# A two-block transformer kernel in fp32: the head norms' sum of squares as two one-pass products of a split operand

### What is the reference?

```python
def _rmsnorm(x, g):
    xf = x.astype(jnp.float32)
    y = xf * lax.rsqrt(jnp.mean(jnp.square(xf), axis=-1, keepdims=True) + EPS)
    return (y * g.astype(jnp.float32)).astype(x.dtype)
...
    for l in range(DEPTH):
        h = _rmsnorm(x, g_mix[l])
        proj = h @ w_in[l]
...
        y_b = _neighbourhood_attn(_rmsnorm(bq, na_qn[l]), _rmsnorm(bk, na_kn[l]), bv, na_rpb[l])
...
        cq = _partial_rope(_rmsnorm(cq, dil_qn[l]), cos, sin)
        ck = _partial_rope(_rmsnorm(ck, dil_kn[l]), cos, sin)
...
        dq = _partial_rope(_rmsnorm(dq, swa_qn[l]), cos, sin)
        dk = _partial_rope(_rmsnorm(dk, swa_kn[l]), cos, sin)
```

### Which lines change?

For each of the six head norms of both layers, ScalarE squares the tile a second time into a rounded fp32r copy, VectorE subtracts that from the fp32 squares, and TensorE multiplies the rounded part and the remaining part by a rounded matrix of ones, in two one-pass products summed in one bank. Before its products TensorE waits for VectorE's subtraction (`s_sqlo`); before, it waited for ScalarE's square (`s_sq`). The subtraction of parts 0 to 3 stands in VectorE's program just ahead of the `flatten` of that part, that of part 4 ahead of the peaks of the first head pair, that of part 5 behind the `flatten` of part 4. The parts lie in tiles that hold other data only later.

```diff
+        def square_parts(p):
+            w = 512 if p < 5 else 256
+            return [v[:, 2 * (p % 2):2 * (p % 2) + 2, :].rearrange("p c t -> p (c t)")[:, 0:w] for v in (br_hi, br_lo)]
...
+            def norm_split(l, p):
+                if p == 0 and l == 0:
+                    pe.wait_ge(s_headr, 1)
+                hi, lo = square_parts(p)
+                n("sq", 1)
+                pe.wait_ge(s_sqlo, 6 * l + p + 1)
+                pe.wait_ge(s_flat, n("norm"))
+                if n("mod"):
+                    pe.wait_ge(s_modout, n("mod"))
+                w = 512 if p < 5 else 256
+                pe.matmul(stat[:, 0:w], heads_r[:, :], hi, start=True, stop=False)
+                pe.matmul(stat[:, 0:w], heads_r[:, :], lo, start=False, stop=True).then_inc(s_sum, 1)
+                n("sum", 1)
                 n("norm", 1)
...
                     if name == "nav":
-                        norm(norm_heads(l, 0))
+                        norm_split(l, 0)
                     if name == "dilq":
-                        norm(norm_heads(l, 1))
+                        norm_split(l, 1)
                         flip(l, 0)
                         flip(l, 1)
...
+            def round_square(l, p):
+                act.activation(square_parts(p)[0], head_tiles(p), ACT.Square).then_inc(s_sqhi, 1)
...
+                if l == 0:
+                    act.wait_ge(s_shared, 16)
+                    copy(heads_r[:, :], heads).then_inc(s_headr, 1)
...
                         if name == of:
                             act.wait_ge(s_accfree, ph.t0 + ph.tiles)
                             squares(norm_heads(l, p))
+                            round_square(l, p)
...
+            def square_rest(l, p):
+                hi, lo = square_parts(p)
+                w = 512 if p < 5 else 256
+                dve.wait_ge(s_sqhi, 6 * l + p + 1)
+                dve.tensor_tensor(lo, sq[:, n("chunk") % 2, 0:w], f32(hi), ALU.subtract).then_inc(s_sqlo, 1)
...
                     part = {"nav": 0, "dilq": 1, "dilv": 2, "swq": 3}.get(name)
                     if part is not None:
+                        square_rest(l, part)
                         flatten(norm_heads(l, part))
                     rest_next(nm + name, 0, None)
...
+                square_rest(l, 4)
                 head_peaks(0, pairs[0])
                 flatten(norm_heads(l, 4))
+                square_rest(l, 5)
                 rest_next(nm + "swkv", 0, None)
```

More of the change, by code:

```diff
@@ L450, in build @@
         warm = sb("warm", [P, 1])
+        heads_r = sb("heads_r", [P, P], F32R)
         cond = sb("cond", [P, DC, 32])
@@ L589, in build @@
         s_plain = sem("s_plain")
+        s_headr = sem("s_headr")
+        s_sqhi = sem("s_sqhi")
+        s_sqlo = sem("s_sqlo")
         s_roped = sem("s_roped")
@@ L1056, in norm @@
                 n("norm", 1)
+            def norm_split(l, p):
[11 more added lines that the diff above has]
+                n("sum", 1)
+                n("norm", 1)
             def norm_half(spec):
@@ L1361, in _ @@
                     if name == "dilv":
-                        norm(norm_heads(l, 2))
+                        norm_split(l, 2)
                         flip(l, 2)
@@ L1365, in _ @@
                     if name == "swq":
-                        norm(norm_heads(l, 3))
+                        norm_split(l, 3)
                     if name in ("nav", "dilv"):
@@ L1385, in _ @@
                 ins.then_inc(s_acc, 1)
-                norm(norm_heads(l, 4))
+                norm_split(l, 4)
                 for tok in range(2):
@@ L1389, in _ @@
                            lambda w, s, k: w[:, s, k * 256 + P:k * 256 + 256], ph.s0 % 2, P)
-                norm(norm_heads(l, 5))
+                norm_split(l, 5)
                 gates_ = gates_block1(0)
@@ L1943, in _ @@
                             squares(norm_heads(l, 5), [(s_accfree, ph.t0 + 1)])
+                            round_square(l, 5)
                             take_root(norm_heads(l, 4))
```

### What does the profiler show before the change?

One profiled execution on the slowest core, in us unless ns is written; L12 is line 12 of the kernel. 1 busy time (PEld: TensorE's weight loads), 2 busy tenths in 40 slices (PEclk: granted clock), 3 DMA queues, 4 the chain that ended last, 5 costly groups with the idle time before them and its releaser, 6 DMA issues.

```text
span 2567.9 us, 44654 instructions
## 1 busy us (share of the span) xinstructions
PE 2509.4 (98%) x18176; PEld 2219.6 (86%) x18176; DVE 1672.8 (65%) x2408; ACT 1303.1 (51%) x2102; POOL 111.9 (4%) x127
## 2 busy tenths in 40 slices
PE   7999999999999999999999999999999999999999
PEld 7998999899899888888877787888888888877999
DVE  6888786797887667365536577355576365556656
ACT  5554664455465566273336467254366263455443
POOL 3001100000100000000031000000000000030000
PEclk9999999999999999999999999999999999999999
DMA  8456767545775646354334345545346444454673
GB/s 241 140 157 197 192 181 209 181 144 159 211 201 159 201 132 173 116 142 129 104 75 148 116 130 160 145 119 145 113 123 177 117 141 123 126 142 141 188 210 112
DMA packets 613986, 392.75 MB, mean 153 GB/s; under 512 B 47879, under 2 KB 609525, under 8 KB 613684
## 3 DMA queue, kind: packets, MB, share of 16 engines
q1 hardware_dynamic: 610740, 383.14, 52.5%
q0 software_dynamic: 2176, 5.86, 1.0%
q10 hardware_dynamic: 896, 1.31, 0.2%
HBM read 389.22 MB, written 1.05 MB: 152 GB/s over the span
## 4 chain that ended last, share of the span: by engine, by line
PE 84%; DVE 7%; ACT 4%; DVEq 2%; issue 1%; DMA 1%; POOL 1%; ACTq 0%; SPq 0%
PE acc L1113 11%; PE acc L1115 11%; PE acc L1114 11%; PE scores L1113 6%; PE scores L1115 5%; PE scores L1114 5%; PE scores L1176 4%; PE scores L1178 3%; PE scores L1177 3%; PE acc L1176 3%; PE acc L1178 3%; PE acc L1177 3%; DVEq L2221 2%; DVE hf L2319 1%; DVE wlo L2239 1%
## 5 line engine op out<-in xcount | busy, mean ns | idle before, releaser
L1649 ACT ACTIVATE whi<-raw 128x2048 fp32r<-128x2048 f32 (+2 forms) x355 | 570.0, 1611 | 681.5 <-PE scores L1178 191.6
L2239 DVE TENSOR_TENSOR wlo<-raw,whi 128x2048 fp32r<-128x2048 f32 (+2 forms) x297 | 610.4, 2055 | 164.6 <-ACT whi L1649 161.8
L1113 PE MATMUL acc<-h,whi 128*128 128x512 f32 (+1 forms) x988 | 355.1, 359 | 7.2 <-DVE wlo L2239 2.9
L1114 PE MATMUL acc<-h,whi 128*128 128x512 f32 (+1 forms) x988 | 352.4, 357 | 0.0
L1115 PE MATMUL acc<-h,wlo 128*128 128x512 f32 (+1 forms) x988 | 352.4, 357 | 0.0
L1113 PE MATMUL acc<-h_hi,whi 128*128 128x256 f32 x1056 | 300.6, 285 | 2.5 <-DVE wlo L2239 2.2
L1114 PE MATMUL acc<-h_lo,whi 128*128 128x256 f32 x1056 | 295.0, 279 | 0.0
L1115 PE MATMUL acc<-h_hi,wlo 128*128 128x256 f32 x1056 | 294.8, 279 | 0.0
L1113 PE MATMUL scores<-h,whi 128*128 128x512 f32 (+1 forms) x608 | 219.8, 361 | 0.8 <-DVE wlo L2239 0.7
L1113 PEld LDWEIGHTS acc<-h,whi 128*128 128x128 f32 x988 | 186.2, 188 | 39.2 <-DVE wlo L2239 5.1
L1115 PE MATMUL scores<-h,wlo 128*128 128x512 f32 (+1 forms) x608 | 219.0, 360 | 0.0
(11 more groups left out here) (416 smaller groups left out, 5436.1 us busy)
## 6 DMA issues: line engine op xcount, KB each, us to landing
raw<-in_ffn_w_in_dram SPq DMA_DIRECT2D x176, 512.0 KB, 5.4
raw<-in_w_mod_dram SPq DMA_DIRECT2D x72, 1024.0 KB, 5.1
raw<-in_w_in_dram SPq DMA_DIRECT2D x62, 1024.0 KB, 5.1
raw<-in_w_up_dram SPq DMA_DIRECT2D x88, 512.0 KB, 5.1
raw<-in_ffn_w_out_dram SPq DMA_DIRECT2D x64, 704.0 KB, 4.6
raw<-in_w_down_dram SPq DMA_DIRECT2D x32, 704.0 KB, 4.5
raw<-in_w_out_dram SPq DMA_DIRECT2D x16, 1024.0 KB, 6.1
raw<-in_w_branch_dram SPq DMA_DIRECT2D x16, 512.0 KB, 6.0
```

What stands on the lines that cost most here:

```text
L1113: pe.matmul(bank, wh, hi[:, c0 + k, 0:width], start=(k == 0), stop=False)
L1114: pe.matmul(bank, wh, lo[:, c0 + k, 0:width], start=False, stop=False)
L1649: return act.activation(out_, in_, ACT.Copy, **kw)
L2239: dve.tensor_tensor(wlo[:, s % 2, 0:el], raw[:, slot, 0:el], f32(whi[:, s % 2, 0:el]), ALU.subtract).then_inc(s_lo, 1)
```

### How long did it take before?

| what | value |
|---|---|
| time, median of 3 runs | 2574.27 us (2573.2 to 2575.53) |
| the profiled execution's own time | 2569.73 us |
| its span | 2567.9 us |
| TensorE matmul busy | 2509.4 us (98%) |
| VectorE busy | 1672.8 us (65%) |
| ScalarE busy | 1303.1 us (51%) |
| chain that ended last, by engine | TensorE 84%, VectorE 7%, ScalarE 4% |
| one-pass product, mostly 512 columns (L1114, `acc<-h,whi`) | mean 357 ns |

### What happened to the run time?

Change in run time: +0.78%.

| | before | after |
|---|---|---|
| time, median of 6 runs | 2574.9 us (2572.15 to 2576.55) | 2593.91 us (2591.56 to 2595.54) |
| ratio of the times, 95% interval | 1 | 1.0078 (1.0068 to 1.0088) |
| the profiled execution's own time; its span | 2569.73 us; 2567.9 us | 2593.9 us; 2592.1 us |

The changed kernel is slower by 0.78%, about 20 us. The two spans differ by 24.2 us, more than the times, because the execution of before that was profiled was about 5 us under its median; a stop later in the program that only the trace of after has is told under what stays open.

A forecast was written before the change was run, and what follows sets the result against it. TensorE, busy 98% of the span, was taken to set the time. Stalls of about 8 us per layer, 16 in all, less 5 saved, gave net plus 11 us: 2585 us, range 2576 to 2592.

The forecast's parts named there:

- TensorE, bound at 98%, would come to wait for VectorE: At the head norms, products now wait for VectorE's subtraction; before, the square was ready a unit earlier and VectorE could be late.
- The waits: TensorE standing at the head norms for VectorE's subtractions: about 8 us for each layer, 16 in all.
- 3 us at the first norm of a layer: Part 0: VectorE comes straight from its convolution taps, then subtracts, so TensorE stands about 3 us.
- 3.6 at the third: Part 2: VectorE arrives at 68.70 us, dilk ended by 66.33; 2.4 + 0.6 + 0.6, about 3.6 us.
- At the second, 1 to 2 us: Part 1: VectorE arrives at 55.49 us, partly hidden by the first stall; 1 to 2 us, an estimate.
- The saving: Two one-pass products for each fp32 sum save at most about 0.47 us, half for part 5; about 5 us over both layers.
- about 8 us for each layer, 16 in all; less 5 saved, net plus 11 us: Sum over both layers: TensorE's stalls at the norms minus the cheaper products, with little later idle time to give it back.
- The strongest way to the other side: VectorE and weight loads run ahead after the first stall, later stalls vanish, weight waits shrink: about 2570 us; faster, chance 0.07.

### Why was the prediction right in direction and wrong in size?

The main cause of the loss: at the norms of the first and third head group, in both layers, TensorE stood 2.9, 3.7, 3.7 and 3.7 us, 13.9 us in all, for a subtraction that VectorE does only after its convolution taps, and after each of these waits it ran at half its clock (1.2 instead of 2.4 GHz), 18.1 us in all, which lost about 8.2 us more. The cheaper products gave back 4.3 us. The sum is plus 17.8 us; measured were 0.78%, 20.1 us (17.5 to 22.7).

- That TensorE, bound at 98%, would come to wait for VectorE where it had waited for ScalarE's early square: right. With the wait kept and the product put back to fp32 the kernel was still slower, by 0.91%; with the subtractions moved far enough ahead (before the weight subtraction of the unit before) the same products and the same added work made it faster by 0.18%.
- The waits: 3 us at the first norm of a layer (measured 2.9 and 3.7) and 3.6 at the third (3.7 and 3.7): right. At the second, 1 to 2 us were forecast and under 0.2 measured in layer 0, with none listed in layer 1: the unit before it ran partly at half clock, so TensorE came late itself. 16 us were forecast for all waits, 13.9 measured.
- The saving: 5 us forecast, 4.3 by the trace and 4.6 by the run with the subtractions moved far enough ahead, where no wait on them was left.
- The step that failed is "about 8 us for each layer, 16 in all; less 5 saved, net plus 11 us": it priced a stop of TensorE at its length. It has no term for the clock. Waits and saving alone, as measured, give 2574.9 + 13.9 - 4.3 = 2584.5 us, inside the range of 2576 to 2592; what the clock took, at least 8.2 us, carries the time past its upper end. When TensorE was given unused products to do in the same waits, its norms started as late as in the changed kernel, the granted clock stayed at 1.00, and the loss fell from 0.78% to 0.50%. With the clock kept up, TensorE reached the second norms sooner and waited there 1.6 and 0.8 us: in the changed kernel the half clock had taken that wait's place. The Trainium skill, TensorE: Matmul & The Clock Gate, Terms, puts the penalty at the throttled time times the share of the clock that is missing, by which 18.1 us at half would cost about 9.1 us, an estimate; the trace's product intervals give 8.2 and the comparison below 9.4.
- The strongest way to the other side, that VectorE runs ahead after the first wait so that the later ones vanish, held only at the second norm. At the third VectorE's chain starts from a weight rounding which itself waits for TensorE, so it shifts with TensorE.

A second way to count comes out a little higher. TensorE has the same 18176 matmul records in the same order before, after, and with the subtractions moved far enough ahead, so starts of one and the same product can be compared. From a product just ahead of each of the four waits to one behind the half clock, the changed kernel takes 7.7, 10.5, 10.5 and 9.0 us, the kernel with the subtractions far enough ahead 3.1, 3.7, 4.1 and 3.5: 23.3 us more, the 13.9 of waits and 9.4 besides. At one product behind the fifth norm of layer 1 (538.0 us after, 518.4 before) the changed kernel is 19.7 us late, nearly the whole measured loss.

What stays open: the sums of waits, clock and saving (plus 17.8 as changed; plus 11.9 with unused products in the waits, from 13.9 + 2.3 of waits less 4.3; minus 4.3 without waits) lie 0.3 to 2.3 us from the measured 20.1, 12.9 and minus 4.6, within the intervals. The run with unused products still contains the waits themselves, and its gain of 7 us is a difference of two ratios measured on separate occasions. Later in the changed kernel's trace stands a stop that no run ties to the change: at 1343.80 us TensorE had waited 3.66 us for a weight subtraction of VectorE, which took 6.58 us there and 2.86 in the trace of the kernel before, and half clock followed. It costs that trace 6.4 us against the one before, and without it the two spans differ by about 18 us. The trace of the kernel with the subtractions far enough ahead has the same stop, the one with unused products has not; how often it comes in executions that were not profiled is not known.

### What carries over to other kernels?

When an operand gains a producer on another engine, ask where that engine's program order puts the new instruction, and compare the time at which each engine reaches the place: an engine that used to be allowed to come late no longer is. Price a stop of a saturated TensorE at its length plus what the granted clock may take afterwards, here 1.6 to 1.7 times the length (22.1 to 23.3 us for 13.9 us of waits); with the fp32 product put back, one stop of four had no such sequel. Moving an instruction up helps only if it passes every wait between: behind a weight subtraction that waits for another engine there were still 10.0 us of waits, against 13.9, and ahead of it none.

### What did the runs show of the hardware?

- The four TensorE idle times of 2.9 to 3.7 us in the changed kernel, and one of 3.3 us with the subtractions placed too late, were each followed by a granted clock of 0.50, for 3.3 to 6.0 us in the changed kernel; idle times of 0.8 and 1.5 us at the norms left it at 1.00. The length of one idle time does not decide it alone: with the fp32 product put back, 3.69 us were followed by 1.00, and in the kernel before idle times of 2.2 and 0.9 us at 887 and 891 us stand around a drop (0.81 on average from 882 to 900 us). The Trainium skill, TensorE: Matmul & The Clock Gate, Part 1, says that the throttled state is the default one and that activity releases it; the run with unused products in the waits agrees (1.00 behind all four).
- Unused products into a bank that the next product overwrites, issued in the waits, kept the clock at 1.00 and, by the ratios, were worth about 7 us although they compute nothing.
- A 512-column fp32 product adds 0.86 us to TensorE's stream, two one-pass products of the same width 0.47 us: 3.7 one-pass products for one fp32 product.
